# One VectorE instruction for each weight piece's low part, in place of a split by columns with GpSimd

**Profiler page.** One profiled execution on the slowest core, in us unless ns is written; L12 is line 12 of the kernel. 1 busy time (PEld: TensorE's weight loads), 2 busy tenths in 40 slices (PEclk: granted clock), 3 DMA queues, 4 the chain that ended last, 5 costly groups with the idle time before them and its releaser, 6 DMA issues.

```text
span 1367.7 us, 14323 instructions; the slowest of 8 cores (1360.3 to 1367.7 us)
## 1 busy us (share of the span) xinstructions
PE 1303.8 (95%) x6045; PEld 1079.4 (79%) x6045; DVE 622.0 (45%) x664; ACT 451.0 (33%) x489; POOL 470.7 (34%) x253
## 2 busy tenths in 40 slices
PE   7999999999999999999998998899999999989985
PEld 5788888888888888888887887888878886667864
DVE  3222222313131313131348539951244348989987
ACT  4321111111121212121214244510155657747653
POOL 3131221212121304040404324401254437858973
PEclk9999999999999999999999999999999999989998
DMA  8520111112110102020202111105212328897991
GB/s 238 162 93 30 63 34 59 49 44 62 31 63 31 62 31 82 12 92 0 93 0 62 49 63 64 45 0 154 86 64 73 102 82 263 294 318 253 346 341 75
DMA packets 29764, 139.11 MB, mean 102 GB/s; under 512 B 3830, under 2 KB 4214, under 8 KB 21124
## 3 DMA queue, kind: packets, MB, share of 16 engines
q1 hardware_dynamic: 28372, 132.34, 29.2%
q10 hardware_dynamic: 1328, 5.85, 1.5%
HBM read 137.61 MB, written 0.52 MB: 101 GB/s over the span
## 4 chain that ended last, share of the span: by engine, by line
PE 74%; DVE 18%; issue 2%; DMA 2%; ACT 2%; POOL 1%; ACTq 1%; SPq 0%; DVEq 0%
PE banks L360 21%; PE banks L361 21%; PE banks L362 21%; DVE x_transposed L328 5%; DVE segments L328 3%; PE banks L967 2%; DVE mixer L793 2%; PE banks L354 2%; PE banks L1163 1%; PE banks L975 1%; DMA raw<-in_w_split 1%; PE banks L356 1%; PE banks L1264 1%; DMA mixer<-in_w_own 1%; PE banks L672 1%
## 5 line engine op out<-in xcount | busy, mean ns | idle before, releaser
L213 POOL TENSOR_TENSOR segments<-raw,segments 128x1024 fp32r<-128x1024 f32 x76 | 186.4, 2464 | 603.6 <-ACT segments L208 603.5
L360 PE MATMUL banks<-x_transposed,segments 128*128 128x512 f32 (+1 forms) x928 | 361.0, 389 | 15.4 <-DVE x_transposed L408 9.1
L361 PE MATMUL banks<-x_transposed,segments 128*128 128x512 f32 (+1 forms) x928 | 359.7, 388 | 0.0
L362 PE MATMUL banks<-x_transposed,segments 128*128 128x512 f32 (+1 forms) x928 | 359.4, 387 | 0.0
L360 PEld LDWEIGHTS banks<-x_transposed,segments 128*128 128x128 f32 x928 | 175.7, 189 | 51.4 <-issue 12.3
L516 DVE TENSOR_TENSOR ffn_work<-ffn_work,banks 128x512 f32<-128x512 f32 x44 | 30.3, 688 | 390.0 <-ACT ffn_work L435 390.0
L362 PEld LDWEIGHTS banks<-x_transposed,segments 128*128 128x128 f32 x928 | 175.7, 189 | 35.6
L361 PEld LDWEIGHTS banks<-x_transposed,segments 128*128 128x128 f32 x928 | 175.7, 189 | 35.1
L528 DVE SCALAR_TENSOR_TENSOR x_and_later<-banks,x_and_later 128x512 f32<-128x512 f32 x176 | 120.3, 689 | 92.9 <-PE banks L362 91.7
L435 ACT ACTIVATE ffn_work<-banks 128x512 f32<-128x512 f32 x44 | 26.3, 598 | 368.1 <-PE banks L362 368.1
L360 PE MATMUL banks<-ffn_segments,ffn_hidden 128*128 128x512 f32 x352 | 137.8, 392 | 0.0
(11 more groups left out here) (237 smaller groups left out, 1768.7 us busy)
## 6 DMA issues: line engine op xcount, KB each, us to landing
raw<-in_w_split SPq DMA_DIRECT2D x99, 512.0 KB, 3.6
mixer<-in_w_own SPq DMA_DIRECT2D x34, 1024.0 KB, 9.6
own_weights<-in_w_own SPq DMA_DIRECT2D x21, 1024.0 KB, 8.4
raw<-in_w_own SPq DMA_DIRECT2D x11, 1024.0 KB, 7.8
x_and_later<-in_x_t SPq DMA_DIRECT2D x8, 512.0 KB, 7.9
x_and_later<-in_x_nat ACTq DMA_DIRECT2D x1, 4096.0 KB, 18.7
mixer<-in_b_vb SPq DMA_DIRECT2D x2, 512.0 KB, 5.2
x_and_later<-in_ln_g SPq DMA_DIRECT2D x2, 512.0 KB, 13.8
```

The costliest lines, as they stand in the source:

```text
L213: nc.gpsimd.tensor_tensor(lo, raw[n % 2], hi, ALU.subtract).then_inc(w_split, 1)
L360: nc.tensor.matmul(ps, lh, rh, start=start, stop=False)
L361: nc.tensor.matmul(ps, lh, rl, start=False, stop=False)
L362: return nc.tensor.matmul(ps, ll, rh, start=False, stop=stop)
```

**Timings so far.**

| what | value |
|---|---|
| time, median | 1370.24 us |
| time, fastest | 1367.36 us |
| the profiled execution, span of its slowest core (4) | 1367.7 us |
| spans of its eight cores | 1360.3 to 1367.7 us |
| busy, TensorE | 1303.8 us, 95% |
| busy, VectorE | 622.0 us, 45% |
| busy, ScalarE | 451.0 us, 33% |
| busy, GpSimd | 470.7 us, 34% |
| data moved by DMA | 139.11 MB, mean 102 GB/s |

**Reference program.**

```python
def swiglu(x, wg, wu, wd):
    return (jax.nn.silu(x @ wg) * (x @ wu)) @ wd

x = layer_norm(DEEPNORM_ALPHA * x + 0.5 * swiglu(x, ffn_wg[0], ffn_wu[0], ffn_wd[0]), ln_g[0], ln_b[0])
mix = token_mix(x, w_in, b_in, ...)      # mLSTM and stick-breaking attention, their gates,
                                         # merged @ w_mix_out
x = layer_norm(DEEPNORM_ALPHA * x + mix, ln_g[1], ln_b[1])
x = layer_norm(DEEPNORM_ALPHA * x + 0.5 * swiglu(x, ffn_wg[1], ffn_wu[1], ffn_wd[1]), ln_g[2], ln_b[2])
gate = jax.nn.sigmoid(x @ w_ple_gate + b_ple_gate)
x = layer_norm(DEEPNORM_ALPHA * x + gate * (p @ w_ple), ln_g[3], ln_b[3])
```

**Patch.** The low part of each piece is one instruction of VectorE over all 2,048 columns. GpSimd keeps only the piece O_PG, which it did whole before. The waits for a low part are then on one engine's semaphore in place of two.

```diff
--- before.py
+++ after.py
@@ -256,11 +256,8 @@
         parts = [(t[:, 2 * OPC * i:2 * OPC * i + OPC], t[:, 2 * OPC * i + OPC:2 * OPC * i + 2 * OPC])
                  for t, i in [(XR, 0), (XR, 1), (XR, 2), (SEG, 0), (SEG, 1)]]
 
-        LO_DVE, LO_POOL = slice(0, 1344), slice(1344, OPC)
-
-        DVE_ALONE = O_O + 4
-
-        POOL_ALONE = O_PG
+
+        POOL_LO = [O_PG]
 
         def slot_of(n):
             if n < O_O:
@@ -279,8 +276,10 @@
 
         def wait_lo(eng, n):
 
-            eng.wait_ge(sem("own_lo_dve"), n - O_O + (1 if n < POOL_ALONE else 0))
-            eng.wait_ge(sem("own_lo_pool"), n - O_O + (1 if n < DVE_ALONE else 0))
+            if n in POOL_LO:
+                eng.wait_ge(sem("own_lo_pool"), POOL_LO.index(n) + 1)
+            else:
+                eng.wait_ge(sem("own_lo_dve"), n - O_O + 1 - sum(m < n for m in POOL_LO))
 
         def load_own(sp, n):
             last = before(n)[-1:]
@@ -320,21 +319,18 @@
                     act.wait_ge(sem("xto"), 2)
                 nc.scalar.copy(parts[(n - O_O) % len(parts)][0], OWN_SLOTS[slot_of(n)]).then_inc(sem("own_hi"), 1)
 
-        def own_lo(eng, ops, c, name, ns):
+        def own_lo(eng, ops, name, ns):
             for n in ns:
 
                 eng.wait_ge(sem("own_hi"), n - O_O + 1)
                 hi, lo = parts[(n - O_O) % len(parts)]
-                ops.tensor_tensor(lo[:, c], OWN_SLOTS[slot_of(n)][:, c], hi[:, c], ALU.subtract).then_inc(sem(name), 1)
+                ops.tensor_tensor(lo, OWN_SLOTS[slot_of(n)], hi, ALU.subtract).then_inc(sem(name), 1)
 
         def own_lo_dve(dve, ns):
-            for n in ns:
-                if n != POOL_ALONE:
-                    own_lo(dve, nc.vector, slice(0, OPC) if n == DVE_ALONE else LO_DVE, "own_lo_dve", [n])
+            own_lo(dve, nc.vector, "own_lo_dve", [n for n in ns if n not in POOL_LO])
 
         def own_lo_pool(pool, ns):
-            for n in ns:
-                own_lo(pool, nc.gpsimd, slice(0, OPC) if n == POOL_ALONE else LO_POOL, "own_lo_pool", [n])
+            own_lo(pool, nc.gpsimd, "own_lo_pool", [n for n in ns if n in POOL_LO])
 
         def va_piece(pe, n):
 
@@ -1752,9 +1748,9 @@
                 if h == H_B - 2:
                     own_x_pool(pool)
                 if h == H_B - 1:
-                    own_lo_pool(pool, range(O_O, DVE_ALONE))
+                    own_lo_pool(pool, range(O_O, O_O + 4))
                 suffix_pool(pool, h)
-            own_lo_pool(pool, range(DVE_ALONE + 1, N_OWN))
+            own_lo_pool(pool, range(O_O + 4, N_OWN))
 
         @blk.tensor
         def _(pe):
```

**Effect.** New time over old: 0.9898, so faster.

| | kernel before | kernel after |
|---|---|---|
| time, median | 1368.61 us | 1355.19 us |
| time, lowest | 1366.43 us | 1352.54 us |
| profiled execution, slowest core | 1367.7 us | 1353.5 us |
| busy, VectorE | 622.0 us | 597.8 us |
| busy, GpSimd | 470.7 us | 307.5 us |

The kernel after takes 13.4 us less; the ratio is 0.9898, 95% interval 0.9890 to 0.9905.

A forecast was written before the change was run, and what follows sets the result against it. The prediction took TensorE as nearly full and DMA as full in the last 245 us. Of some 14 us at stake, 9 us back plus about 2 us from the clock gave 1370 - 11 = 1359 us, range 1350 to 1367 us.

The forecast's parts named there:

- the split costs more than it saves: Last stage, low parts: shared, VectorE needs 3.07 us for 1,344 columns and GpSimd 3.02 us for 704; VectorE alone 2.28 us.
- 0.7 us a piece and some 40 us in all: VectorE time that one instruction per low part should free in the last 245 us, over 62 weight pieces.
- little of it lies on the path: Last 245 us: of some 40 us of VectorE time freed, 9 us of idle time was expected back.
- the two walls: Last 245 us: TensorE nearly full at 0.22 us a matmul, and DMA at share 1.00, 3.0 us per piece; neither gets faster.
- Where the idle time would come back: TensorE's idle time, 5.3 us at 1160 to 1200 us and 4.0 us at 1305 to 1325 us; two thirds expected back.
- 4.0 us in the FFN's last 20 us: 1305 to 1325 us: TensorE issues 73 matmuls where 91 would fit; the left side's low part queues behind weight pieces.
- 5.3 us of TensorE's idle time: 1160 to 1200 us: TensorE issues 158 matmuls where 182 would fit, matching 5.3 us of waits for GpSimd's low parts.
- small gaps elsewhere: Further idle time of TensorE outside the two counted windows, bringing the total at stake to some 14 us.
- The clock: About 2 us gained because the clock is granted in full where TensorE no longer pauses.
- The way to the other side: Behind the layer norms VectorE does each piece 0.7 us later, full DMA wins nothing back; time near 1374 us, no chance given.

**Why the prediction was right, and where its sum was off.**

**The outcome and its cause.** The kernel went from 1368.61 to 1355.19 us because VectorE and GpSimd hold each other up when both subtract. Side by side a share of 1,344 columns took VectorE 3.07 us and one of 704 took GpSimd 3.02 us, where the whole piece takes VectorE 2.28 us alone. From the end of the attention to the FFN's last transposes VectorE was busy 185.3 us before and 161.9 us after (core 5). With the change kept and only long GpSimd subtractions added, which no weight piece ahead of the last gate waits for, the kernel was back at 1367.07 us, against 1368.24 us for the kernel before on the same chip: in the FFN they loaded VectorE as the split had (98.33 and 98.98 us busy), ahead of it by 4.7 us more. The Trainium skill has the rule in "SBUF — State Buffer", section "Who interferes with whom": a VectorE instruction with two SBUF inputs contends with a GpSimd instruction that reads SBUF. The trace agrees: VectorE's 1,344 columns take 1.55 us where GpSimd is idle as they start, and 3.06 us where a share of GpSimd's has just started, ending 1.42 us after that share, as the kernel before shows in two of the last gate's pieces (timeline, core 5, both engines: start, duration, operation):

```profile
1340.84 1.55 DVE L328 TENSOR_TENSOR segments<-mixer,segments 128x1344 fp32r<-128x1344 f32 x1
1342.31 3.06 DVE L328 TENSOR_TENSOR x_transposed<-raw,x_transposed 128x1344 fp32r<-128x1344 f32 x1
...
1342.08 1.87 POOL L328 TENSOR_TENSOR x_transposed<-raw,x_transposed 128x704 fp32r<-128x704 f32 x1 [5.74 <-ACT x_transposed L321]
```

**That the split costs more than it saves** was said, and was right. The size, 0.7 us a piece and some 40 us in all, was too large: the mean over the 61 low parts that VectorE takes part in was 2.60 us before and 2.29 us after (core 5), 0.3 us a piece, 19 us in all. The prediction priced every piece at the contended 3.07 us. On core 5 that holds for 33 of the 60 shared pieces (3.0 to 3.1 us); 17, where GpSimd's share was nearer its end, took VectorE 1.9 to 2.7 us, and 10, where VectorE started first or met GpSimd idle, 1.55 us. Other instructions of VectorE, which the prediction left out, gained as well: together its busy time fell by 23.4 us.

**That little of it lies on the path** was right as well, and a run with half of the loads shows one of the two walls that the prediction named. The prediction said that TensorE was nearly full and that the feeding of pieces by DMA would stay as it is. With half of each piece's bytes from the FFN on the kernel took 1348.10 us, and the FFN's stretch fell to 92.8 us on nearly every core, from 97.75 us after the change (102.2 us before it). So of the FFN's 102.2 us some 9.4 us could be had at all, the change took 4.4 us, and the loads hold the other 5 us. In the chain of work that ended last, the FFN after the change goes from load to load (core 5: start, duration, what):

```profile
1256.20 13.59 DMA own_weights<-in_w_own
...
1269.81 1.93 ACT segments L320
...
1271.75 2.30 DVE segments L327
...
1274.07 15.11 DMA own_weights<-in_w_own
```

Before the change this chain went from low part to low part on VectorE, 72% of it from 1226 to 1332 us (core 4); after it, 53% from 1215 to 1320 us is loads (core 5). The scatter agrees: before, seven cores were within 102.0 to 102.9 us; after, they spread from 94.9 to 100.7 us; with half of the loads they were within 91.8 to 93.0 us. It is a sign and no proof, as TensorE's clock differed among the cores too (after, 0.97 on the one with 95.6 us and 0.93 on the one with 100.7 us). The two limits lie close together: the DMA share was 0.99 to 1.00 in the middle of the FFN before the change too. The loads ran at a DMA share of 1.00 with 333 to 351 GB/s between 1245 and 1305 us after it. The Trainium skill, "HBM Reference", section "Specifications (TRN2)", gives about 358 GB/s for each core when both of a pair read; these rows lie just below it.

**Where the idle time would come back** was the step that failed. The prediction counted on 4.0 us in the FFN's last 20 us, where TensorE waits for the FFN's left low part behind weight pieces on VectorE. That wait stayed: 4.7 us in all before, 4.1 us after, since the piece ahead of it on VectorE now comes late from DMA (the same chain, at the FFN's end):

```profile
1293.47 13.92 DMA own_weights<-in_w_own
...
1307.41 1.92 ACT x_transposed L320
...
1309.35 2.29 DVE x_transposed L327
1311.64 0.61 DVE ffn_hidden L1329
```

The FFN gained 4.4 us all the same, but elsewhere; that so much came from it, where the prediction had counted on some two thirds of 4.0 us, is luck. It gained at its start: in the 20 us behind the norm, core 5 had 66 matmuls at a DMA share of 0.57 before, and 77 at 0.76 after, 11 matmuls or some 2.4 us of the 2.7 us that this core gained (windows, before and then after: length; PE, PEld, DVE, ACT and POOL busy with instructions; granted clock, DMA share, GB/s):

```profile
1223.50:1243.50 20.00, 18.13 (x66) 12.76 (x65) 18.65 (x12) 16.05 (x13) 13.03 (x6) 0.83 0.57 201
```

```profile
1217.30:1237.30 20.00, 19.36 (x77) 14.54 (x76) 17.72 (x14) 15.82 (x11) 0.00 (x0) 0.85 0.76 263
```

A slot is free for the next load once its piece's low part is written; that the loads run fuller there because this comes sooner is argued from these windows, and no run shows it by itself.

**The stretch ahead of the mix's layer norm was sized too small.** The prediction found 5.3 us of TensorE's idle time between 1160 and 1200 us and took two thirds of what it found; the stretch from the end of the attention to the norm gave 8.4 us. (Its "small gaps elsewhere", about 5 of the 14 us at stake, rest on no row.) The direct waits did not show it: on core 5 those for GpSimd's shares, 5.2 us, went, but those for VectorE's low parts grew from 3.2 to 5.9 us. The stretch went there from 98.1 to 89.3 us, and VectorE's busy time in it fell by 86.32 - 79.75 = 6.6 us. Some 3.6 us of that is in the low parts (60.6 us for 25 pieces, then 57.0 us) and 3 us in VectorE's other instructions, which GpSimd had held up too. One of them, before and then after (busy us, mean ns):

```profile
L1223 DVE TENSOR_TENSOR mixer_parts<-mixer,mixer_parts 128x1024 fp32r<-128x1024 f32 x1 | 2.7, 2684 | 2.5 <-POOL mixer L1202 2.5
```

```profile
L1219 DVE TENSOR_TENSOR mixer_parts<-mixer,mixer_parts 128x1024 fp32r<-128x1024 f32 x1 | 1.2, 1226 | 2.5 <-POOL mixer L1198 2.5
```

How the 8.4 us divide can only be estimated. With the change kept and short GpSimd subtractions of 120 columns added that no piece waits for, VectorE was busy 3.0 us longer in this stretch and the stretch 2.3 us longer; at that rate the 6.6 us are worth about 5 us. The rest is left for TensorE's clock and for shares that GpSimd wrote late. The kernel before with one further piece whole on VectorE, a piece whose share GpSimd wrote late behind the attention's sums, was 1.9 us shorter here, but VectorE's busy time fell by 1.35 us in that run too, so it does not show what a late share costs by itself.

**The clock** was given 2 us. In the stretch ahead of the norm the granted clock rose from 0.93 to 0.98, in the FFN it stayed at 0.95 (core 5; each is a mean of time at 2.4 GHz, 1.00, and at 1.2 GHz, 0.50). No row stood behind the term: the windows whose idle time the prediction counted had the clock at 1.00 and 0.99. It came out near all the same. In the kernel before, cores 0 and 6 had 0.96 ahead of the norm and took 96.9 us; cores 2, 3, 5 and 7 had 0.93 and took 98.1 to 98.2 us, with VectorE as busy (86.3 to 86.5 us). (Cores 1 and 4, at 0.95, took 96.7 and 98.0 us.) By these 1.2 us, the rise to 0.98 is worth some 1 to 2 us, an estimate. The clock may follow TensorE's pauses there as much as cause them: it was 0.93 again with long GpSimd subtractions and no shared piece.

**The way to the other side**, VectorE late behind the norms with all columns to do and loads that cannot make up for it, did not come about: the FFN's first 20 us got fuller, not emptier (77 matmuls in place of 66).

**Left open** are the 2.3 us behind the FFN. The last three pieces' low parts account for 0.8 us on core 5 (7.43 us before, from 1340.84 to 1348.27 us; 6.66 us after). With the split kept from the FFN on only, the stretch took 33.85 us as before, and with half of the loads 30.3 us on all eight cores, so the split has a part in it and, after the change, the loads. Core 5 gained only 0.3 us in this stretch, with a granted clock of 0.87 before and 0.84 after; the rest was not taken apart.

**What to carry to other kernels.**

Splitting one elementwise subtraction by columns between VectorE and GpSimd can take longer than leaving it whole: compare the duration of each share while both run with that of the whole on VectorE alone, and look at what else VectorE runs beside GpSimd. When an engine that sets the pace gets faster, look for what is full next in the same stretch: here it was the loads in the FFN, where 3.3 us more of VectorE's time then cost nothing, while ahead of the norm 3.0 us more still cost 2.3 us. That limits the gain, 13.4 us here from 23.4 us of VectorE time. Compare stretches of single cores between instructions that both kernels have: here the FFN agreed on nearly all cores while VectorE set its pace and scattered once the loads did. A run that takes one piece from an engine also changes what else that engine held up, so read the whole stretch before calling it a test of one cause.

**What the runs showed of the hardware that was not expected.**

- Which of the two engines waits goes by which started first. In the kernel before, on core 5, VectorE's 1,344 columns took 1.56 us where GpSimd's share started 0.04 us behind them, and that share 3.07 us; where a share had started 1.4 us ahead, VectorE's took 3.06 us.
- How much VectorE loses depends on the length of GpSimd's instruction. Beside pairs of 120 columns VectorE's 2.29 us became 2.37 us in the mean and 2.5 us at most, while GpSimd's 0.39 us became 1.02 us (median); beside one of 704 columns VectorE's 2.28 us became 3.44 us.
- In that last pair GpSimd's instruction, which took 1.36 us where it started first, ended 1.31 us after VectorE's had begun, and VectorE's ended 2.13 us after that: 1.16 us more than alone.
